# Hybrid encoder block on one core: attention probabilities divided before their transposes, split in halves, and multiplied two heads at a time

### Which function is being tuned?

```python
s_band = einsum('bnqkgd,bnskd->bnkgqs', qb, kb) * scale - slopes * dist      # |t - s| <= 128
s_meta = einsum('bnqkgd,bmkd->bnkgqm', qb, k_meta) * scale
probs = softmax(concatenate([s_band, s_meta, s_sink], axis=-1), axis=-1)
out = einsum('bnkgqs,bnskd->bnqkgd', probs[..., :3 * BLOCK], vb) \
    + einsum('bnkgqm,bmkd->bnqkgd', probs[..., 3 * BLOCK:3 * BLOCK + N_META], v_meta)
...
h = h + (g_attn * attn + g_rec * rec) @ w_out        # rec: two RG-LRU scans times GeLU
h = h + hierarchical_moe(rms_norm(h, norm_ffn_g))
return rms_norm(h, final_norm_g)[:, N_META:]
```

### Which lines change?

Probabilities are divided by their sum (the sink is now one more column of the exponential) before they are transposed. They are transposed in rounds of up to two key blocks for both heads, split into a high and a low half (ScalarE, VectorE), and multiplied as three fp32r passes of 256 columns, both heads side by side, with the values as the stationary factor, so the output comes transposed. Blocks of the two heads alternate, and with that the order of work of PE, ScalarE and VectorE in the turn. Values are split once (V_hi, V_lo). The second head's scores carry a factor 2 that the bias step takes back, and one bias table serves both heads. The loop is split into two loops of two turns. At the start, half of the first transposes are put between the parts of the first key projection, the first weight split moves from GpSimd to VectorE, and the warm-up products go from 14 to 11. The zero fill goes out two parts a turn on the SP queue. At the end the last tile's pair rows are loaded first.

```diff
--- before.py
+++ after.py
@@ -446,8 +446,7 @@
     S_META = {1: 0, 2: 0, 3: 384, 4: 256}
     S_TOK = {1: META, 2: META, 3: 0, 4: 0}
     S_V = {1: (1, 2), 2: (1, 2, 3), 3: (2, 3, 4), 4: (3, 4)}
-    PT_N = {a: (a + 1 if a <= 4 else a + 2) for a in range(8)}
-    OT_N = {0: 6, 1: 10}
+    ROUNDS = {1: ((1, 2), (0,)), 2: ((1, 2), (3, 0)), 3: ((2, 3), (4, 0)), 4: ((3, 4), (0,))}
 
...
@@ -502,6 +501,10 @@
                                  view[:, r, bass.ds(b, 2), :]).then_inc(w_in_ok[s], 16)
             load_unit("mix", 5, it, cols(w_in_v, c + COL_Y))
             load_unit("mix", 6, it, cols(w_in_v, c + (COL_Y + P)))
+            sp.wait_ge(zero_ok, 1)
+            for d in range(2):
+                sp.dma_start(y_dram[bass.ds(c + d * P, P), :].rearrange("p (a t) -> p a t", a=2),
+                             rec[0:P, 6:8, :]).then_inc(y_zeroed, 16)
         with sp.Fori(0, 8) as m:
...
@@ -585,7 +588,7 @@
     @block.gpsimd
     def _(pool):
...
@@ -636,12 +635,11 @@
         with pool.Fori(0, 4) as it:
             ch.body(it, 2)
 
-            def head_bias(hh):
+            def head_bias():
                 pool.wait_ge(cur_ok, it + 1)
-                pool.wait_ge(tt_ok, it * 8 + 4 * hh)
+                pool.wait_ge(tt_ok, it * 8)
                 pool.sem_inc(flush, 1)
-                nc.gpsimd.tensor_scalar(ndh[:, :], nd[:, :], cur[:, 13, hh:hh + 1], None, ALU.mult
-                                        ).then_inc(ndh_ok, 1)
+                nc.gpsimd.tensor_scalar(ndh[:, :], nd[:, :], cur[:, 13, 0:1], None, ALU.mult).then_inc(ndh_ok, 1)
 
...
@@ -746,7 +743,7 @@
         pool.wait_ge(y_out, more * 32 + 32)
         pool.sem_inc(flush, 1)
         for j in range(2):
-            for i in range(TT):
+            for i in (TT - 1, 0, 1, 2):
                 if j:
...
@@ -830,16 +828,12 @@
         split_hi("kv", 5)
         for c in range(2):
             act.wait_ge(v_full, c + 1)
-            nc.scalar.activation(V[:, 1:TT + 1, c * P:(c + 1) * P],
+            nc.scalar.activation(V_hi[:, 1:TT + 1, c * P:(c + 1) * P],
                                  v_ps[c][:, :].rearrange("p (t c) -> p t c", c=P), ACT.Copy)
-            nc.scalar.activation(V[0:META, 0, c * P:(c + 1) * P], s_ps[0:META, c, 0:P], ACT.Copy
-                                 ).then_inc(v_rows_ok, 1)
+            nc.scalar.activation(V_hi[0:META, 0, c * P:(c + 1) * P], s_ps[0:META, c, 0:P], ACT.Copy
+                                 ).then_inc(vT_ok, 1)
         ch.close()
 
-        act.wait_ge(zero_ok, 1)
-        for c in range(2 * TT):
-            act.dma_start(y_dram[c * P:(c + 1) * P, :].rearrange("p (a t) -> p a t", a=2),
-                          rec[0:P, 0:2, :]).then_inc(y_zeroed, 16)
         with act.Fori(0, 4) as it:
             ch.body(it, 6)
             r = act.snap(it * 2)
@@ -866,7 +860,7 @@
                 made(act, "mix", 2 + hh, it)
                 if hh == 0:
                     act.wait_ge(s_full, it * 8)
-                nc.scalar.activation(qT_hi[:, hh, :], pj[:, hh, :], ACT.Copy, scale=HD ** -0.5).then_inc(qh_ok, 1)
+                nc.scalar.activation(qT_hi[:, hh, :], pj[:, hh, :], ACT.Copy, scale=(1 + hh) * HD ** -0.5).then_inc(qh_ok, 1)
 
...
@@ -911,48 +905,55 @@
                                      bias=cur[:, 9 + d, bb:bb + 1], scale=cur[:, 9 + d, bb:bb + 1]).then_inc(a_ok, 1)
 
             def exps(a):
-                hh, j = divmod(a, 4)
+                j, hh = divmod(a, 2)
                 act.wait_ge(neg_ok, it * 8 + (a + 1))
-                if a < 4:
-                    act.wait_ge(onorm_ok, it * 2)
-                w = S_W[j + 1]
-                nc.scalar.activation(s_sb[a % 2][:, 0:w], s_sb[a % 2][:, 0:w], ACT.Exp, bias=nmax[:, hh, j:j + 1],
+                w = S_W[j + 1] + 1
+                nc.scalar.activation(s_sb[hh][:, 0:w], s_sb[hh][:, 0:w], ACT.Exp, bias=nmax[:, hh, j:j + 1],
                                      accum_out=rsum[:, hh, j:j + 1]).then_inc(p_ok, 1)
 
-            def exp_sink(hh):
-                act.wait_ge(onorm_ok, it * 2 + hh)
-                nc.scalar.activation(esink[:, :], nmax[:, hh, :], ACT.Exp, bias=cur[:, 14, hh:hh + 1]
-                                     ).then_inc(es_ok, 1)
-
-            def evac_o(hh):
-                act.wait_ge(pt_full, it * 10 + OT_N[hh])
+            def probs_hi(n):
+                j, q = divmod(n, 2)
+                act.wait_ge(pt_full, it * 8 + (n + 1))
+                act.wait_ge(o_done, it * 8 + n)
                 act.sem_inc(flush, 1)
-                nc.scalar.activation(attn[:, bass.ds(r + hh, 1), :].rearrange("p a t -> p (a t)"), pt_ps[:, :],
-                                     ACT.Copy).then_inc(pt_free, 1)
+                rows, cols = (META, 2 * P) if ROUNDS[j + 1][q] == (0,) else (P, 4 * P)
+                nc.scalar.activation(pT_hi[0:rows, 0:cols], pt_ps[0:rows, 0:cols], ACT.Copy).then_inc(pT_hi_ok, 1)
+
+            def evac_o(g):
+                act.wait_ge(o_done, it * 8 + 4 * (g + 1))
+                act.sem_inc(flush, 1)
+                nc.scalar.activation(attn[:, bass.ds(r, 2), 2 * g * P:2 * (g + 1) * P],
+                                     o_ps[:, :].rearrange("p (h t) -> p h t", h=2), ACT.Copy).then_inc(o_free, 1)
 
             q0 = lru_a(3, 0)
             lru_x(4, 0)
             exps(0)
+            exps(1)
             q1 = lru_a(5, 2)
-            exps(1)
+            q2 = lru_a(6, 1)
+            probs_hi(0)
             lru_decay(q0, 0)
+            lru_x(7, 1)
+            probs_hi(1)
             lru_decay(q1, 2)
             exps(2)
-            q2 = lru_a(6, 1)
-            lru_x(7, 1)
             exps(3)
-            exp_sink(0)
             q3 = lru_a(8, 3)
+            probs_hi(2)
             split_hi("mix", 6, it)
+            probs_hi(3)
+            evac_o(0)
+            lru_decay(q2, 1)
             exps(4)
-            lru_decay(q2, 1)
+            exps(5)
             lru_decay(q3, 3)
-            exps(5)
+            probs_hi(4)
             split_hi("mix", 7, it)
+            probs_hi(5)
             exps(6)
-            evac_o(0)
             exps(7)
-            exp_sink(1)
+            probs_hi(6)
+            probs_hi(7)
             act.wait_ge(w_ok, it * 4 + 4)
             for d in range(2):
                 o = META * d
@@ -960,7 +961,7 @@
                                      ).then_inc(sq_ok, 1)
             p = 1
             made(act, "mix", 6, it)
-            act.wait_ge(y_zeroed, 16 * 2 * TT)
+            act.wait_ge(y_zeroed, it * 32 + 32)
             act.sem_inc(flush, 1)
             nc.scalar.activation(rec[:, bass.ds(r, 2), :], pj[:, 2 * p:2 * p + 2, :], ACT.Gelu_apprx_tanh
                                  ).then_inc(gelu_ok, 1)
...
@@ -1199,10 +1199,10 @@
         first_norm(2)
         first_var(4)
         first_norm(3)
+        first_norm(4)
         dve.wait_ge(prmT_ok, 1)
         tp = s_ps[:, 0, 0:104]
         V_.tensor_copy(g12[:, :, :], tp[:, 88:104].rearrange("p (g b) -> p g b", b=8)).then_inc(gain_ok, 1)
-        first_norm(4)
         V_.tensor_copy(PV[:, 0:5, :], tp[:, 0:40].rearrange("p (g b) -> p g b", b=8))
         V_.tensor_scalar(PV[:, 5:9, :], tp[:, 40:72].rearrange("p (g b) -> p g b", b=8), 0.5, None, ALU.mult)
         V_.tensor_copy(spt[:, 2, :], tp[:, 72:88]).then_inc(prm_ok, 1)
@@ -1221,12 +1221,14 @@
             V_.tensor_tensor(w_lo[s][:, :, :], w_raw[s][:, :, :], w_hi[s][:, :, :].bitcast(F32), ALU.subtract
                              ).then_inc(w_lo_ok[s], 1)
 
+        split_lo("kv", 0)
         for k in range(KT):
+            if k == 5:
+                split_lo("kv", 1)
             dve.wait_ge(nT_hi_ok, k + 1)
             V_.scalar_tensor_tensor(nT_lo[:, k, META:T], pj[:, k % 4, :], g12[:, 0, k:k + 1],
                                     nT_hi[:, k, META:T].bitcast(F32), ALU.mult, ALU.subtract).then_inc(nt_lo_ok, 1)
...
@@ -1263,11 +1265,17 @@
         split_lo("kv", 4)
         softplus()
         split_lo("kv", 5)
+        for c in range(KV):
+            dve.wait_ge(vT_ok, 2 + c + 1)
+            V_.tensor_tensor(V_lo[:, 1:TT + 1, c * P:(c + 1) * P], v_ps[c][:, :].rearrange("p (t c) -> p t c", c=P),
+                             V_hi[:, 1:TT + 1, c * P:(c + 1) * P].bitcast(F32), ALU.subtract)
+            V_.tensor_tensor(V_lo[0:META, 0, c * P:(c + 1) * P], s_ps[0:META, c, 0:P],
+                             V_hi[0:META, 0, c * P:(c + 1) * P].bitcast(F32), ALU.subtract).then_inc(v_rows_ok, 1)
         ch.close()
 
...
-                V_.scalar_tensor_tensor(qT_lo[:, hh, :], pj[:, hh, :], HD ** -0.5, qT_hi[:, hh, :].bitcast(F32),
+                V_.scalar_tensor_tensor(qT_lo[:, hh, :], pj[:, hh, :], (1 + hh) * HD ** -0.5, qT_hi[:, hh, :].bitcast(F32),
                                         ALU.mult, ALU.subtract).then_inc(q_ok, 1)
 
             def scores(a):
 
-                hh, j = divmod(a, 4)
+                j, hh = divmod(a, 2)
                 w, o = S_W[j + 1], S_ND[j + 1]
```

(268 more changed lines are left out.)

6 lines of the change are left out of this document (1 added, 5 removed).

### What did one profiled run look like?

One profiled execution on the slowest core, in us unless ns is written; L12 is line 12 of the kernel. 1 busy time (PEld: TensorE's weight loads), 2 busy tenths in 40 slices (PEclk: granted clock), 3 DMA queues, 4 the chain that ended last, 5 costly groups with the idle time before them and its releaser, 6 DMA issues.

```text
span 839.7 us, 12993 instructions
## 1 busy us (share of the span) xinstructions
PE 810.5 (97%) x4147; PEld 675.8 (80%) x4147; DVE 579.9 (69%) x720; ACT 484.0 (58%) x610; POOL 201.8 (24%) x179
## 2 busy tenths in 40 slices
PE   7989999999999999999999997999999999999995
PEld 5988888888888788888887885888888888888873
DVE  5537796787887952333332357999989899898885
ACT  6346557548557632222222356388888878888863
POOL 5012353343623611111111000422222322221120
PEclk9999999999999999999999999999999999999999
DMA  6461221231221133333332973499999999999986
GB/s 182 129 253 51 77 60 40 75 100 48 59 69 50 50 101 100 100 100 100 100 98 78 349 251 126 132 383 388 379 365 370 371 370 375 371 368 365 389 191 183
DMA packets 139927, 162.53 MB, mean 194 GB/s; under 512 B 9480, under 2 KB 85360, under 8 KB 139904
## 3 DMA queue, kind: packets, MB, share of 16 engines
q1 hardware_dynamic: 133280, 145.98, 51.7%
q0 software_dynamic: 5472, 12.07, 5.2%
q10 hardware_dynamic: 1152, 4.19, 1.3%
HBM read 154.36 MB, written 15.73 MB: 203 GB/s over the span
## 4 chain that ended last, share of the span: by engine, by line
PE 57%; issue 23%; DVE 7%; POOL 4%; DMA 3%; ACT 3%; ACTq 1%; DVEq 0%; POOLq 0%
PE pj L2031 19%; PE pj L1760 13%; PE s_ps L2043 9%; PE pj L1748 4%; DMA resid<-y_rows 3%; POOL gated_sum L686 2%; DVE lru_w L1369 2%; PE pj L2012 2%; PE po_ps L1823 1%; PE s_ps L1714 1%; PE s_ps L1799 1%; PE pj L1848 1%; DVE w_lo L1221 1%; PE po_ps L1824 1%; ACTq L841 1%
## 5 line engine op out<-in xcount | busy, mean ns | idle before, releaser
L1408 DVE TENSOR_TENSOR e_lo<-e_raw,e_hi 128x2048 fp32r<-128x2048 f32 x94 | 213.8, 2290 | 26.3 <-ACT e_hi L1007 25.4
L1007 ACT ACTIVATE e_hi<-e_raw 128x2048 fp32r<-128x2048 f32 x94 | 178.3, 1913 | 11.2 <-PE pj L2031 10.4
L1221 DVE TENSOR_TENSOR w_lo<-w_raw,w_hi 128x1024 fp32r<-128x1024 f32 x71 | 96.7, 1372 | 86.8 <-ACT w_hi L803 86.4
L803 ACT ACTIVATE w_hi<-w_raw 128x1024 fp32r<-128x1024 f32 x72 | 74.7, 1051 | 63.6 <-PE pj L1760 60.9
L1760 PE MATMUL pj<-nT_hi,w_hi 128*128 128x512 f32 x256 | 102.0, 399 | 2.9 <-DVE w_lo L1221 2.9
L1760 PE MATMUL pj<-nT_lo,w_hi 128*128 128x512 f32 x256 | 101.4, 396 | 0.0
L1760 PE MATMUL pj<-nT_hi,w_lo 128*128 128x512 f32 x256 | 100.7, 393 | 0.0
L2031 PE MATMUL pj<-e_lo,chunk_xT_hi 128*128 128x512 f32 x256 | 99.7, 390 | 0.0
L2031 PE MATMUL pj<-e_hi,chunk_xT_hi 128*128 128x512 f32 x248 | 98.2, 396 | 0.0
L2031 PE MATMUL pj<-e_hi,chunk_xT_lo 128*128 128x512 f32 x248 | 96.8, 390 | 0.0
L1760 PEld LDWEIGHTS pj<-nT_hi,w_hi 128*128 128x128 f32 x256 | 48.1, 188 | 14.2 <-ACT xr_pad L856 2.2
(11 more groups left out here) (363 smaller groups left out, 1712.2 us busy)
## 6 DMA issues: line engine op xcount, KB each, us to landing
e_raw<-in_moe_w_gate_dram SPq DMA_DIRECT2D x32, 1024.0 KB, 15.3
e_raw<-in_moe_w_up_dram SPq DMA_DIRECT2D x32, 1024.0 KB, 14.1
e_raw<-in_moe_w_down_dram SPq DMA_DIRECT2D x32, 1024.0 KB, 15.2
w_raw<-in_w_in_dram SPq DMA_DIRECT2D x88, 256.0 KB, 3.5
y_rows<-rec ACTq DMA_DIRECT2D x8, 512.0 KB, 5.9
w_raw<-in_w_attn_branch_dram SPq DMA_DIRECT2D x16, 256.0 KB, 4.2
w_raw<-in_w_rec_branch_dram SPq DMA_DIRECT2D x16, 256.0 KB, 3.0
w_raw<-in_w_out_dram SPq DMA_DIRECT2D x16, 256.0 KB, 4.3
```

The lines of the kernel that those rows point to most:

```text
L803: nc.scalar.activation(w_hi[s][:, :, :], w_raw[s][:, :, :], ACT.Copy).then_inc(w_hi_ok[s], 1)
L1007: nc.scalar.activation(e_hi[k % CONV][:, :], e_raw[k % RAW][:, :], ACT.Copy).then_inc(e_hi_ok, 1)
L1221: V_.tensor_tensor(w_lo[s][:, :, :], w_raw[s][:, :, :], w_hi[s][:, :, :].bitcast(F32), ALU.subtract).then_inc(w_lo_ok[s], 1)
L1408: V_.tensor_tensor(e_lo[k % RAW][:, :], e_raw[k % RAW][:, :], hi[:, :].bitcast(F32), ALU.subtract).then_inc(e_lo_ok, 1)
```

### How long did it take before?

| | us |
|---|---|
| time, median of 3 (lowest, highest) | 843.74 (843.09, 844.16) |
| the profiled execution: time, span | 841.42, 839.7 |
| busy in the span: PE, DVE, ACT, POOL | 810.5, 579.9, 484.0, 201.8 |
| stretch 111 to 169 (one turn), busy: PE, DVE, ACT, POOL | 56.73, 45.67, 34.87, 24.36 |
| ScalarE: attention output 128x512 out of PSUM (L930); decay's tanh 128x528 (L907) | 0.59; 0.82 |
| VectorE: one_minus 128x528 (L1324); reciprocal 128x4 (L1331) | 0.70; 0.18 |
| GpSimd: one square (L652), as the chain of waits shows it | 1.07 |
| ScalarE's eight issues of the zero fill (L841), in the chain at | 46.8 to 53.9 |
| PE idle before MATMUL, 60:420, by releaser: w_lo, s_sb, attn | 2.6, 1.5, 1.4 |
| DMA of the last pair rows (resid<-y_rows) in the chain | 818.96 to 828.61 |

### What was predicted before the run?

TensorE was taken as the limit in the four mixer turns; the terms gave 4 x (5 + 4 + 2.5 - 3.6) = 32 us, less 4 us, taken as 24 us: 868 us, range 845 to 884.

### Faster or slower?

Run time went up by 7.7%.

The changed kernel took 909.14 us (median of four runs, 907.90 to 910.25) against 843.95 us before (843.09 to 846.32): a ratio of 1.0771, with a 95% interval of 1.0747 to 1.0795. The profiled execution took 909.21 us with a span of 907.4 us.

What follows compares the result with a forecast made beforehand.

Steps and rivals of the forecast that it cites:

- The saving: TensorE in the mixer turns: values 7.8 to 5.1 us, two 0.45 us transposes gone; 3.6 us a turn, 14 in all.
- The third pair's wait: In each mixer turn, TensorE idles between the first half's last values and the next transposes; about 5 us lost.
- The other pairs: The other three pairs of heads in a mixer turn lose 1 to 2 us each, 4 us together.
- The turn's end: Square root behind the last probabilities' evacuation; products, scans, weight split follow, one TensorE unit covers: 2 to 3 us lost.
- The discount: On the whole sum: counts of waits in series are usually somewhat too large, so 24 us was taken.
- Start and end: Kernel's start and end: transposes fill waits, no ScalarE zero fill, last tile's rows earlier; about 4 us given back.
- The way to the other side: Turns' waits mostly overlap TensorE's queued work, some 1 us a turn stays; about 830 us; faster 0.15.

### Why was the prediction wrong?

The changed kernel lost 65 us (909.1 against 844.0 us). The main cause is the new order of ScalarE's and VectorE's work in the mixer turns, which makes TensorE wait: its waits there went from 5.5 to 62.6 us. The largest single piece is the square root at a turn's end, moved behind the last evacuations of probabilities, which starts the chain to the next turn's second weight split too late: put back alone it gave 27 us (882.1 us). With the third pair's exponentials put first as well the gain was 31.5 us (877.7 us), and with the decays put behind the third pair's evacuation too 35 us (873.8 us), a last step that the intervals don't separate. On top of that, leaving out the early division gave 11 us (862.5 us), and multiplying in one pass, with the low halves of the probabilities nearly left out, 6 us (856.5 us). So order is about half of the loss, and 14 us stay without a shown cause. TensorE's clock at half speed behind the long waits is contained in these sums: with the waits filled by unused products the turns got 15 us shorter.

The prediction of 868 us, range 845 to 884, had the direction and the mechanism of the waits, left the clock out, and missed the size by 41 us. Point by point:

- **The saving**, 3.6 us a turn or 14 us in all, was put too high. The size of one product was nearly right (0.13 us in one round, 0.12 forecast), but TensorE's work did not shrink by 14 us. Busy times of the turns, before and in the kernel whose waits were filled with unused products:

```profile
67.40:294.70 227.30, 221.82 (x1313) 190.08 (x1312) 180.36 (x275) 141.86 (x233) 94.25 (x55) 1.00 0.22 63
66.60:349.10 282.50, 256.51 (x1391) 211.94 (x1390) 192.54 (x348) 157.50 (x257) 86.59 (x51) 0.99 0.22 65
```

The 162 unused products there take about 0.23 us each, 37 us, which leaves 219 us against 222. By this estimate some 3 us were saved, or 5 with one stretch of half clock taken off. One place where time went is seen, though not measured apart: the projections are now cut into eight pieces a turn instead of six, and the step from a piece's last product to what follows can be longer than its usual 0.23 us without showing as idle; in the changed kernel one such product started at 105.91 and the values behind it at 106.42.
- **The third pair's wait**, about 5 us a turn as a chain of evacuation, decay, exponentials, square, one_minus and divisions: 5.39 us measured. **The other pairs**, 4 us: with them all waits ahead of transposes and values came to (31.2 + 3.0) / 4 = 8.6 us a turn, against 9 forecast. This part was right. But the wait is not what the order is worth: with the exponentials alone put first the kernel came down 8 us, not the 20 then expected, because 9.8 of the 15.8 us taken from the transposes came back ahead of the values.
- **The turn's end**, "2 to 3 us" a turn for the chain of square root, GpSimd products, scans and weight split, is the step that failed most clearly. The mechanism was right and the size was not. The waits for the weight split were 27.0 us in all, 6.7 a turn, against 2.6 in total before. The rows would have given it: the chain from the square root to the next turn's second unit had taken 14.2 us (96.59 to 110.83), it was said to start at the turn's end, and only 5.9 us of the next unit cover it, which leaves some 7 us with the 1 us by which it starts ahead taken off. The subtraction was not made. This term was 14 us too small.
- **The clock** was left out. TensorE was at full speed before, and it was taken to stay so. Within idle stretches of 5.4 and 6.7 us it fell to half speed (granted clock 0.50, so 1.2 of 2.4 GHz), and the next 6 and 5 us of work ran at that speed. This term stood at nothing; measured with seven of the eight long waits filled, it is 15 us. The Trainium skill, in "TensorE: Matmul & The Clock Gate", Part 1, says that the throttled state is the default and that activity releases it; the trace agrees, since filling the waits with unused products kept the clock at 1.00 in the same stretches.
- **The discount**: the count gave 28 us net and 24 was taken, since such counts were held to be too large. Nothing in the profile bore that out. The measured waits of the pairs came close to the count (8.6 against 9 us a turn), those of the turn's end far above it.
- **Start and end**, 4 us back: the start gave 6.1 us (first queries at 61.3 instead of 67.4 us), branches and the rest took 3.6, so 2.5 us net. Together with 14 us at the turn's end, 15 of clock, about 10 of missing saving and 4 of discount this makes some 44 us, near the 41 missed; the terms overlap, so it is an estimate and no proof.
- **The way to the other side**, that the waits overlap with queued work and 830 us come out, did not occur: between the last values of the first half and the next transposes TensorE has nothing in its order.

What was left open: 14 us of the loss stay after orders, division and halves are all taken out (856.5 against 842.1 us). TensorE still waits 36 us in the turns there. Handling both heads in step is the suspect, not a shown cause.

### What carries over to other kernels?

When an engine is busy 97% of the time, work taken from it is worth little if the new order makes it wait; for every place where it will wait, take the length of the whole chain from the trace, subtract the time by which the chain starts ahead and the work that covers it, and use the result without a discount. Ask of every instruction that is moved which far chain it starts: the square root feeds GpSimd, the scans and a weight split, and TensorE needs that split 14 us later. Check a saving by TensorE's busy time in the stretch and not by the size of one product. Add the clock to any wait of several microseconds of TensorE, and expect part of a wait that is taken away to come back at the next step.
